# Three waits of a two-layer decoder step: a product's first tile waits chunk by chunk, a weight load is moved ahead, a running sum waits for its clearing only

## The diff under test

Three edits. In the down products, `pe_stream` is called with `split`, so that the first tile waits before each chunk of `hs` for that chunk's low half, in place of one wait for all of them ahead of the product; the first of the four pairs thereby leaves the loop. In `sp_cd_in`, the load of the second pair of `cd_z` is put ahead of the wait for the norm and of the five small transfers, and the later loop starts at the third pair. In the norms, DVE's first addition to `sum_sq` waits for a new semaphore that POOL's clearing of `sum_sq` raises, in place of POOL's first addition to `sum_x`; POOL itself no longer waits for the end of that clearing.

```diff
--- before.py
+++ after.py
@@ -1385,7 +1385,7 @@
                 ins.then_inc(set_free[s], 1)
                 at_end = isinstance(i, int) and 2 * i + s == DC - 1
                 if ln is not None and not at_end:
-                    dve.wait_ge(sem("sum_x_ready"), SUMMED * ln + 2)
+                    dve.wait_ge(sem("sums_cleared"), ln + 1)
                     dve.wait_ge(sem("sq_ready"), DC * ln + 2 * i + s + 1)
                     dve.wait_ge(sem("sq_used"), SUMMED * ln + 2 * i + s + 1)
                     dve.tensor_tensor(sum_sq[:], sum_sq[:], sq[:], ALU.add).then_inc(sem("sq_used"), 1)
@@ -1414,7 +1414,7 @@
                 pool.wait_ge(sem("mv_used"), 2 * (ln // 3) + 1)
             then = chain(pool, "pool")
             then(pool.memset(sum_x[:], 0.0))
-            then(pool.memset(sum_sq[:], 0.0))
+            pool.memset(sum_sq[:], 0.0).then_inc(sem("sums_cleared"), 1)
 
             def body(i, sides=2):
                 for s in range(sides):
@@ -1879,8 +1879,7 @@
         def pe_ff(pe, L):
             for q, n in enumerate(FF_GROUPS):
                 pe_stream(pe, f"gu{L}_{q}", xs, split=(sem("ln_lo"), DC * (3 * L + 1)) if q == 0 else None)
-                pe.wait_ge(sem("ff_lo"), ff_base(L, q) + n + 1)
-                pe_stream(pe, f"down{L}_{q}", hs, nk=n)
+                pe_stream(pe, f"down{L}_{q}", hs, nk=n, split=(sem("ff_lo"), ff_base(L, q) + 1))
 
         def act_ff(act, L):
             for q, n in enumerate(FF_GROUPS):
@@ -1985,6 +1984,7 @@
             return lambda i: (wcd[:, :, ds(c0 + 256 * i, P)], wcd[:, :, ds(c0 + 256 * i + P, P)])
 
         def sp_cd_in(sp):
+            load_pair(sp, G0["cd_z"] + 1, *cd_src("cd_z")(1))
             sp.wait_ge(sem("ln_lo"), DC * 3)
             sp.dma_start(work_state, A["state_conv"][0].rearrange("b j c -> (b j) c")).then_inc(sem("w_small_in"), 16)
             sp.dma_start(w_small[:], wcd[:, :, SI + CCH:SI + CCH + SH]).then_inc(sem("w_small_in"), 16)
@@ -1994,7 +1994,7 @@
                                  ).then_inc(sem("w_small_in"), 16)
             sp.dma_start(O["conv_state_sample"][0, :, 0:CONVW - 2], A["state_conv"][0, :, 1:CONVW - 1]).then_inc(sem("stored"), 16)
             for name in ("cd_z", "cd_gu", "cd_xbc", "cd_gv"):
-                sp_stream(sp, name, cd_src(name), skip=(name == "cd_z"))
+                sp_stream(sp, name, cd_src(name), skip=2 * (name == "cd_z"))
 
         work_state = flat[0:DECB * (CONVW - 1), 0:CCH]
 
```

## The program it belongs to

```python
def _post(x, sub, g, b):
    return _ln(ALPHA * x + sub, g, b)

def _swiglu(x, wg, wu, wd):
    return (jax.nn.silu(x @ wg) * (x @ wu)) @ wd

def _cross_attn(x, mk, mv, wq, wo):
    ...
    return o @ wo

for i in range(DEPTH):
    if i % 2 == 0:      # layer 0: forgetting attention and causal pooling, projections w_in_ab, w_out_ab
        ...
    else:               # layer 1: state-space heads and a gated MLP, projections w_in_cd, w_out_cd
        ...
    yp = _post(yp, mix_p, ln_mix_g[i], ln_mix_b[i])
    mk, mv = _mem_kv(mem_prompt, w_xk[i], w_xv[i])
    yp = _post(yp, _cross_attn(yp, mk, mv, w_xq[i], w_xo[i]), ln_x_g[i], ln_x_b[i])
    yp = _post(yp, _swiglu(yp, w_gate[i], w_up[i], w_down[i]), ln_ff_g[i], ln_ff_b[i])
    # ys, the single tokens, likewise
```

## Baseline

| | us |
|---|---|
| median of 3 runs | 3779.9 |
| the three runs | 3771.68, 3779.9, 3780.56 |
| span of the profiled execution, first to last instruction | 3773.9 |
| PE busy | 3353.7 (89%) |
| DVE busy | 1434.2 (38%) |
| ACT busy | 1026.4 (27%) |
| POOL busy | 337.1 (9%) |

### Profiler output for the unedited kernel

One profiled execution on the slowest core, in us unless ns is written; L12 is line 12 of the kernel. 1 busy time (PEld: TensorE's weight loads), 2 busy tenths in 40 slices (PEclk: granted clock), 3 DMA queues, 4 the chain that ended last, 5 costly groups with the idle time before them and its releaser, 6 DMA issues.

```text
span 3773.9 us, 54500 instructions
## 1 busy us (share of the span) xinstructions
PE 3353.7 (89%) x21318; PEld 3162.6 (84%) x21318; DVE 1434.2 (38%) x2140; ACT 1026.4 (27%) x1411; POOL 337.1 (9%) x255
## 2 busy tenths in 40 slices
PE   7985779799989999999799965697999899999997
PEld 6973449697989999999689954696989899999996
DVE  1565444605342222122503546856144422122226
ACT  2123442514231011011413325434232411111112
POOL 1664102000100000000100020010001000000001
PEclk9986999999999999999899987899999999999998
DMA  4673752316111111111122115322261111111112
GB/s 136 207 240 108 236 152 61 106 48 231 45 34 44 45 45 44 45 45 41 42 78 67 50 47 168 126 67 80 79 229 39 39 44 45 45 44 45 45 38 58
DMA packets 366737, 319.80 MB, mean 85 GB/s; under 512 B 19680, under 2 KB 308881, under 8 KB 366211
## 3 DMA queue, kind: packets, MB, share of 16 engines
q1 hardware_dynamic: 346527, 295.66, 25.1%
q10 hardware_dynamic: 19940, 21.96, 1.7%
q0 software_dynamic: 144, 0.52, 0.0%
HBM read 287.69 MB, written 30.74 MB: 84 GB/s over the span
## 4 chain that ended last, share of the span: by engine, by line
PE 77%; DVE 9%; issue 4%; DMA 4%; ACT 3%; POOL 1%; SPq 1%; DVEq 0%; ACTq 0%; POOLq 0%
PE ps L329 65%; PE ps L1696 2%; PE ps L1432 1%; DVE spl_w L314 1%; POOL kpage L1111 1%; PE ps L988 1%; PE ps L716 1%; PE ps L1058 1%; PE ps L1038 1%; DVE x L1477 1%; PE ps L1674 1%; ACT x L1491 1%; DMA vpage<-in_cache_fox_v 1%; DVE prob L1003 1%; DVE x L1483 0%
## 5 line engine op out<-in xcount | busy, mean ns | idle before, releaser
L329 PE MATMUL ps<-xs,spl_w 128*128 128x344 f32 x12456 | 1991.5, 322 | 45.0 <-DVE spl_w L314 26.6
L329 PEld LDWEIGHTS ps<-xs,spl_w 128*128 128x128 f32 x12456 | 1985.3, 190 | 48.1 <-DVE spl_w L314 28.5
L314 DVE TENSOR_TENSOR spl_w<-raw_w,spl_w 128x1024 fp32r<-128x1024 f32 x268 | 339.2, 1266 | 765.4 <-ACT spl_w L310 761.4
L329 PE MATMUL ps<-hs,spl_w 128*128 128x344 f32 x3168 | 513.2, 325 | 27.5 <-DVE hs L1915 27.5
L329 PEld LDWEIGHTS ps<-hs,spl_w 128*128 128x128 f32 x3168 | 511.7, 192 | 29.0 <-issue 29.0
L310 ACT CAST spl_w<-raw_w 128x1024 fp32r<-128x1024 f32 x268 | 279.4, 1042 | 394.3 <-PE ps L329 362.4
L1913 DVE TENSOR_TENSOR sum_x<-sq,ps 128x1032 f32<-128x1032 f32 x44 | 54.1, 1229 | 351.4 <-PE ps L329 351.4
L1897 ACT CAST hs<-sum_x 128x1032 f32 (+1 forms) x44 | 46.4, 1055 | 472.0 <-DVE sum_x L1913 472.0
L1400 ACT ACTIVATE sq<-x 128x1032 f32 (+1 forms) x48 | 51.2, 1068 | 414.9 <-DVE x L1382 232.0
L1111 POOL TENSOR_TENSOR kpage<-kpage,qb 128x1024 f32<-128x1024 f32 x64 | 154.6, 2441 | 96.7 <-DMA kpage<-in_cache_fox_k 96.7
L1416 POOL MEMSET sum_x<- 128x1032 f32 x6 | 5.8, 960 | 1761.4 <-DVE hs L1915 1468.4
(11 more groups left out here) (385 smaller groups left out, 2864.7 us busy)
## 6 DMA issues: line engine op xcount, KB each, us to landing
kpage<-in_cache_fox_k SPq DMA_DIRECT2D x128, 256.0 KB, 3.4
vpage<-in_cache_fox_v SPq DMA_DIRECT2D x128, 256.0 KB, 2.9
raw_w<-in_w_gate SPq DMA_DIRECT2D x44, 512.0 KB, 3.7
raw_w<-in_w_up SPq DMA_DIRECT2D x44, 512.0 KB, 3.7
mkv<-in_cache_mem_k SPq DMA_DIRECT2D x16, 1024.0 KB, 8.5
raw_w<-in_w_down SPq DMA_DIRECT2D x32, 512.0 KB, 3.9
raw_w<-in_w_in_cd SPq DMA_DIRECT2D x28, 512.0 KB, 3.6
spill_d<-acc ACTq DMA_DIRECT2D x16, 516.0 KB, 2.7
```

The source lines that it names most:

```text
L314: dve.tensor_tensor(spl_w[:, s, 1], raw_w[:, s], spl_w[:, s, 0].bitcast(F32), ALU.subtract).then_inc(lo_ready, 1)
L329: mm = pe.matmul(ps[:, 3 * s + t, 0:width], spl_w[:, s, a, k], part[:, k, width * t:width * (t + 1)], start=(k == 0 and step == 0), stop=( ...
```

## Timing with the edit

Run time went down by 1.7%.

| | before | after |
|---|---|---|
| median, us | 3778.71 (4 runs, 3771.68 to 3780.56) | 3715.08 (4 runs, 3711.02 to 3716.79) |
| ratio | 1 | 0.9834, 95% interval 0.9822 to 0.9846 |
| profiled span, us | 3773.9 | 3713.3 |

The forecast was 3720.6 us, 5.5 more than measured; the medians differ by 63.6 us, where 59.3 was forecast. The profiled spans differ by 60.6 us. To see where, I divided both timelines of TensorE at the same points. A number is the time from the first matmul of a stretch to the first of the next.

A forecast was written before the change was run, and what follows sets the result against it. The bound was taken to be TensorE's matmuls plus its waits. Down products (39.5 us), `cd_z` (11.9) and `xo` norms (7.9) sum to 59.3 us, which from the median of 3779.9 gives 3720.6 us; range 3712 to 3737.

The forecast's parts named there:

- The bound and the three places: TensorE's matmuls and waits set the time; waits for `hs` (27.5 us), split weights (43.1) and POOL (31.5) are touched.
- Part A: Down products, six places: chunk-by-chunk waits for `hs` return 39.5 us of idle time and slow clock.
- clock term: Down products: matmuls no longer run slowly after idling, 2.4 us for four products and 1.2 for two, 12.0 us.
- idle term: Down products: all of TensorE's six waits for `hs` go, 27.5 us.
- rival (4): Down products: written-out pairs starve TensorE of instructions, so no change (3777 us) or slower (3796); chance 0.05.
- Part B: `cd_z`, second weight pair: the earlier load cuts TensorE's gap from 14.59 to 2.7 us, returning 11.9 us.
- its clock loss stays: `cd_z`: the run behind the remaining gap stays slow, 70.03 against 68.3 us.
- the upper side: `cd_z`: 1.7 us more than the 11 to 12.6 us bounds if the clock holds behind the gap.
- Rival (3): `cd_z`: the stall only moves to the third pair's load, so 8 us come back, 3728.5 us; chance 0.04.
- Part C: `xo` norms of both layers: DVE no longer waits for POOL's addition, returning 4.7 us idle and 1.6 clock twice, 7.9.
- Rival (2): `xo` norms: POOL's late addition keeps DVE's operands locked, so nothing is gained there, 3728.5 us; chance 0.06.
- Rival (1): Same stretches: the lower clock comes at other places, so 12.0 + 3.2 us stay, 3736 us; chance 0.07.

The follow-up runs named there:

- the filled kernel: The kernel before, with 26 matmuls that nothing reads put into each of the six waits ahead of a down product; ratio 0.9959.
- part C alone: The kernel before, with only the norms' edit: DVE's first addition to `sum_sq` waits for POOL's clearing, not for POOL's addition; ratio 0.9980.
- part A alone: The kernel before, with only the chunk-by-chunk waits for `hs` in the down products; ratio 0.9896.

## Review

### Why the prediction was right, point by point

**The bound and the three places** were read rightly: TensorE's wait for `hs` and DVE's wait for POOL in the earlier trace rows are gone, the wait for split weights fell from 43.1 to 26.2 us, with 2.8 in place of 14.6 as its longest piece, and nothing new came in their place.

**Part A**, 39.5 us forecast, measured 41.0: 21.92 + 20.63 less 1.5 us that the first gate/up product of layer 0 contributed (below). The clock term of 12.0 is what the filled kernel returned. The idle term was mis-sized by 1.0: 27.5 us is counted from the end of a matmul's row to the start of the next, but matmuls start every 0.158 us and a row lasts 0.32, so each of the six gaps hides another 0.16 us. The clock term was mis-sized by 0.6: the rows of the six down products add up to 513.16 us before and 500.56 after, 12.6 less, since a product of 432 lost 1.4 and not 1.2, and those of 576 in layer 1 lost 2.5. Together that is the measured 41. Waits per chunk and a written-out pair cost nothing: TensorE has no gap at the six seams, and rival (4) is out. The rule of the Trainium skill ("Runtime: NRT & Kernel Launch", § Instruction fetch mechanics) about taken branches is not contradicted, but no stall of that kind shows in these loops.

**Part B**, 11.9 forecast, measured 12.1 for the gap. The statement that its clock loss stays was wrong: 1.58 us came back as well, the upper side that the bounds had named. That it did is luck as far as the runs show (last section). Rival (3) had its mechanism (the third pair's load waits in the queue) but not its size.

**Part C**, 7.9 forecast, measured 7.5, 8.1 alone. The difference lies at the start of `xo` in layer 0: its 576 matmuls, without a gap in them, took 93.84 us in the changed kernel and 93.31 in part C alone. Rival (2) fell by DVE's row at 951.79; DVE is held only beside an addition that POOL is running.

**Rival (1)**, the clock loss that only moves, fell: the stretches without gaps hold 1.00.

**Outside the sum**: the seam in the first gate/up product of layer 0, with its gap of 1.96 us unchanged, is followed by 159.40 us in place of 160.93, 1.5 us less; in layer 1 it is still 160.92. No step of the prediction foresaw this, and the gap's length doesn't tell it, so it is luck too. So the table's sum exceeds the forecast by 1.5 (A) + 0.2 + 1.6 (B) + 1.5 (this seam) - 0.4 (C) = 4.4 us, of which 3.1 are the two runs whose clock happened to hold; the 3.1 us lost in the other stretches have nothing to do with them.

### What to carry to other kernels

A gap in front of TensorE is to be priced with the slow matmuls behind it: here six gaps of 4.6 us cost 6.8 us each. Where a product waits for the last of several chunks, waiting chunk by chunk hides the whole tail of the producer, as long as the chunks before it last longer than that tail. And when a wait is on a chain, ask what the waiting queue passes on: behind DVE's wait stood a weight split, and in front of SP's load stood two transfers in 4-byte pieces. When two steps of a queue change places, look also for what is tied to one of them: the evacuation that went behind the split took its table load along.

### What was not expected of the hardware

The two transfers of 16 values in 4-byte pieces hold up both queues, not only their own: in the kernel before, ACT's spill, issued beside them, landed after 10.9 us (median of all spills 2.7); with the two put late, the longest spill took 6.3. In the six microseconds behind them the transfer engines were busy for 0.05 of their time (landing of the spills from 1790 to 2250 us, before, then with the two late; then the stretch before, columns as in the earlier trace rows):

```profile
DMA to landing us min/median/max: 2.6/2.7/10.9
...
DMA to landing us min/median/max: 2.6/2.7/6.3
...
1870.00:1876.00 6.00, 0.00 (x0) 0.00 (x0) 0.00 (x0) 0.00 (x0) 0.00 (x0) 0.86 0.05 0
```

The clock behind a short gap does not follow from the gap's length alone. At `xo` of layer 1, gaps of 2.10 to 2.82 us in six profiles were each followed by 69.97 to 70.00 us for 432 matmuls. At `cd_z`, gaps of 2.47, 2.47 and 2.71 us were followed by 68.45 or 68.46, and one of 2.20 by 69.95. At `xo` of layer 0 one place shows both: the run behind the gap of 2.48 us before takes 70.00 us, with part A alone, behind 2.46, it takes 68.45:

```profile
962.35 68.45 PE L329 MATMUL ps<-xs,spl_w 128*128 128x344 f32 x432 [2.46 <-DVE spl_w L314]
```

And the seam of the first gate/up product, with 1.96 us each time, was followed by 159.39 or 159.40 us three times and by 160.89 to 160.93 otherwise. What decides it stays open.
